# Two weight halves at a time in the first expert product of a one-core diffusion block

## What was changed

The loop over the halves goes in steps of two. TensorE does the wide matmuls of two halves one after the other, then the narrow ones of both. The waits go with them: the second half's `w_high` is waited for after four wide matmuls and not after eight matmuls; both `w_low` are waited for after eight wide ones. The first half's `w_free` is raised after twelve matmuls of the pair, where it was raised after eight; the second half's after sixteen, as before. The route stays behind the second half of a tile. Nothing changes on the other engines.

```diff
+            def wide_half(h):
+
+                for q in range(4):
+                    k = 4 * (h % 4) + q
+                    mm(PS[:, h // 4, :], w_hi[:, h % SPLIT, q * P:(q + 1) * P], h2[:, :, k, :], start=(k == 0),
+                       stop=False, skip_group_check=True)
+
+            def narrow_half(h):
+
+                for q in range(4):
+                    k = 4 * (h % 4) + q
+                    ins = mm(PS[:, h // 4, 0:T], w_lo[:, h % SPLIT, q * P:(q + 1) * P], h2_h[:, k, :], start=False,
+                             stop=(k == KT - 1), skip_group_check=True)
+                return ins
+
             def first_product(b0, n, routing=False):
                 with pe.Fori(b0, b0 + n) as b:
-                    for h in range(8):
+                    for h in range(0, 8, 2):
                         i = h // 4
                         pe.wait_ge(S["w_high"], 8 * b + (2 * U_U + h + 1))
                         if h % 4 == 0:
                             pe.wait_ge(S["sides_summed"], 2 * b + (i + 1))
-                        for q in range(4):
...
+                        wide_half(h)
+                        pe.wait_ge(S["w_high"], 8 * b + (2 * U_U + h + 2))
+                        wide_half(h + 1)
                         pe.wait_ge(S["w_low"], 8 * b + (2 * U_U + h + 1))
-                        for q in range(4):
...
-                        used(ins)
-                        if routing and h % 4 == 1:
+                        used(narrow_half(h))
+                        pe.wait_ge(S["w_low"], 8 * b + (2 * U_U + h + 2))
+                        used(narrow_half(h + 1))
+                        if routing and h % 4 == 0:
                             route(2 * b + (i - 2 * b0), i)
```

More of the change, by code:

```diff
@@ L1307, in first_product @@
                             pe.wait_ge(S["sides_summed"], 2 * b + (i + 1))
-                        for q in range(4):
-                            k = 4 * (h % 4) + q
-                            mm(PS[:, i, :], w_hi[:, h % SPLIT, q * P:(q + 1) * P], h2[:, :, k, :], start=(k == 0),
-                               stop=False, skip_group_check=True)
+                        wide_half(h)
+                        pe.wait_ge(S["w_high"], 8 * b + (2 * U_U + h + 2))
+                        wide_half(h + 1)
                         pe.wait_ge(S["w_low"], 8 * b + (2 * U_U + h + 1))
-                        for q in range(4):
-                            k = 4 * (h % 4) + q
-                            ins = mm(PS[:, i, 0:T], w_lo[:, h % SPLIT, q * P:(q + 1) * P], h2_h[:, k, :], start=False,
-                                     stop=(k == KT - 1), skip_group_check=True)
-                        used(ins)
-                        if routing and h % 4 == 1:
+                        used(narrow_half(h))
+                        pe.wait_ge(S["w_low"], 8 * b + (2 * U_U + h + 2))
+                        used(narrow_half(h + 1))
+                        if routing and h % 4 == 0:
                             route(2 * b + (i - 2 * b0), i)
```

## What the kernel has to compute

```
def one_chunk(args):
    hc, ic, gc = args
    u_sel = u[ic]
    act = jax.nn.gelu(jnp.einsum('cd,ced->ce', hc, u_sel))
    wts = (gc * act.astype(jnp.float32)).astype(v.dtype)
    return jnp.einsum('ce,ced->cd', wts, v[ic])
```

## Baseline

| | |
|---|---|
| time, median of 3 runs | 2080.51 us (2080.49 to 2080.63) |
| the profiled execution's own time | 2078.2 us |
| its span | 2076.4 us |
| TensorE matmul busy | 2040.4 us, 98% of the span |
| VectorE busy | 1708.3 us, 82% |
| ScalarE busy | 1170.1 us, 56% |
| wide matmuls of the first product (L1310) | 2048 |
| narrow matmuls of the first product (L1315) | 2048 |
| route passes (L1298) | 384, eight for each of 48 tiles |
| granted TensorE clock | 0.996 |

### Its profile

The page is one execution under the profiler, slowest core; times in us unless marked ns, Lnnn a source line. Parts: engine busy times, 40 slices in busy tenths (PEclk is TensorE's granted clock), DMA queues, the critical chain, the costliest instruction groups (busy, mean ns, idle before and its releaser), DMA issues.

```text
span 2076.4 us, 37339 instructions
## 1 busy us (share of the span) xinstructions
PE 2040.4 (98%) x11334; PEld 1725.8 (83%) x11334; DVE 1708.3 (82%) x3094; ACT 1170.1 (56%) x2324; POOL 308.2 (15%) x265
## 2 busy tenths in 40 slices
PE   6999999999999999999999999999999999999997
PEld 4578888668999988888888888888888888888886
DVE  4467777897778788888877888888789999989997
ACT  3332225676455555555565666666666666666666
POOL 0000000000000000000010211111355554323320
PEclk9999999999999999999999999999999999999999
DMA  9978787401768555555577644445799999999992
GB/s 387 408 264 304 279 286 278 156 1 36 278 247 314 190 183 181 192 187 187 190 276 258 217 162 162 162 162 187 260 354 372 371 358 356 352 355 363 388 352 98
DMA packets 161065, 524.90 MB, mean 253 GB/s; under 512 B 34992, under 2 KB 35808, under 8 KB 160352
## 3 DMA queue, kind: packets, MB, share of 16 engines
q1 hardware_dynamic: 123984, 452.63, 60.3%
q0 software_dynamic: 20576, 67.20, 9.3%
q10 hardware_dynamic: 16432, 4.19, 0.9%
HBM read 515.52 MB, written 8.39 MB: 252 GB/s over the span
## 4 chain that ended last, share of the span: by engine, by line
PE 92%; DVE 3%; DMA 2%; ACT 1%; issue 1%; DVEq 0%; SPq 0%; ACTq 0%
PE PS L944 23%; PE PS L1310 23%; PE PS L1315 12%; PE PS L1362 5%; PE PS L1367 5%; PE PS L1363 5%; PE PS L1366 5%; PE PS L1364 5%; PE PS L1298 2%; PE PS L1014 1%; DVE st L1622 1%; PE PS L1147 1%; PE PS L931 1%; DMA ada_t<-w_ada 1%; DMA raw<-stream 1%
## 5 line engine op out<-in xcount | busy, mean ns | idle before, releaser
L508 ACT ACTIVATE w_hi<-raw 128x512 fp32r<-128x512 f32 x1088 | 681.4, 630 | 651.8 <-PE PS L944 257.9
L1414 DVE TENSOR_TENSOR w_lo<-raw,w_hi 128x512 fp32r<-128x512 f32 x1088 | 731.3, 689 | 226.5 <-ACT w_hi L508 212.3
L1310 PE MATMUL PS<-h,w_hi 128*128 128x512 f32 x2048 | 562.9, 396 | 0.0
L1310 PEld LDWEIGHTS PS<-h,w_hi 128*128 128x128 f32 x2048 | 349.7, 189 | 46.6
L1315 PEld LDWEIGHTS PS<-h,w_lo 128*128 128x128 f32 x2048 | 313.7, 189 | 43.7
L1315 PE MATMUL PS<-h,w_lo 128*128 128x256 f32 x2048 | 325.4, 281 | 0.0
L1362 PE MATMUL PS<-w_hi,p_hl 128*128 128x512 f32 x512 | 199.5, 390 | 0.7 <-DVE p_hl L1999 0.6
L1363 PE MATMUL PS<-w_hi,p_hl 128*128 128x512 f32 x512 | 199.2, 389 | 0.0
L1366 PE MATMUL PS<-w_lo,p_hl 128*128 128x512 f32 x512 | 199.2, 389 | 0.0
L1367 PE MATMUL PS<-w_lo,p_hl 128*128 128x512 f32 x512 | 199.2, 389 | 0.0
L1364 PE MATMUL PS<-w_hi,p_hl 128*128 128x512 f32 x512 | 199.2, 389 | 0.0
(11 more groups left out here) (262 smaller groups left out, 3130.5 us busy)
## 6 DMA issues: line engine op xcount, KB each, us to landing
raw<-stream SPq DMA_DIRECT2D x544, 512.0 KB, 4.1
ada<-w_ada SPq DMA_DIRECT2D x112, 512.0 KB, 5.1
raw_far<-stream SPq DMA_DIRECT2D x104, 512.0 KB, 6.6
ada_t<-w_ada SPq DMA_DIRECT2D x64, 512.0 KB, 8.0
ada_u<-w_ada SPq DMA_DIRECT2D x16, 512.0 KB, 4.5
values_scratch<-A ACTq DMA_DIRECT2D x1, 2560.0 KB, 17.3
x_c<-x_ctx SPq DMA_DIRECT2D x1, 2048.0 KB, 7.7
x<-x_lat SPq DMA_DIRECT2D x1, 2048.0 KB, 15.1
```

What stands on the lines that cost most here:

```text
L508: nc.scalar.activation(w_hi[:, (2 * j + hf) % SPLIT, :], ring[:, j, hf * HALF:(hf + 1) * HALF], ACT.Copy).then_inc(S["w_high"], 1)
L1310: mm(PS[:, i, :], w_hi[:, h % SPLIT, q * P:(q + 1) * P], h2[:, :, k, :], start=(k == 0), stop=False, skip_group_check=True)
L1414: V_.tensor_tensor(w_lo[:, h % SPLIT, :], ring[:, h // 2 % RAW, at_:at_ + HALF], w_hi[:, h % SPLIT, :].bitcast(F32), ALU.subtract).then_in ...
```

## On the chip

Slower: a run takes 0.73% more time than it did.

The changed kernel takes 2096.57 us (median of 4 runs, 2093.08 to 2096.65) against 2080.50 us. The ratio is 1.0073, with a 95% interval of 1.0056 to 1.0091: slower by 16.1 us. Forecast were 2093.3 us and a range of 2087 to 2098. (The two profiled executions lie 18.3 us apart, since the one of the kernel before took 2.3 us less than its median.)

The account below looks back on a forecast made before the run. TensorE, busy nearly throughout, was taken to bound the kernel. Plain pairs -1.6, routed tiles +12.9 and edges +0.55 and +0.93 gave +12.8 us on 2080.5, so 2093.3 us, range 2087 to 2098.

Parts of the forecast that it names:

- Part one: TensorE's matmul spacing in 160 plain pairs: 2.80 us each instead of 2.81, -1.6 us in all; bounds -6.4 to +1.6.
- The rival of an order that costs nothing: Plain pairs stay at 2.81 us, spacing not depending on neighbours; 2094.9 us in all; chance 0.12.
- Part two: ScalarE's queue in 46 routed tiles: relu 0.22 us late for the route, period 6.77 against 6.49 us, +12.9 us.
- the sum: All terms added, over both products' edges, plain and routed tiles: +12.8 us.
- The second route without a gelu ahead: Second route of the first product: ScalarE's chain is 0.49 us shorter, more than it lacks, so no wait.
- Part three: Edges: first route waits +0.55 us longer, the second product's first matmul +0.93 us longer.
- What stays hidden: Other engines' waits: VectorE's tightest `w_lo` margin beside sorting falls from 1.01 to 0.08 us; counted nothing, up to 1 us.
- The rival of VectorE being late in 32 turns: Sorting turns of the scores: waits of 0.2 us each, +6.4 us, 2099.7 us in all; chance 0.08.
- What I said would show it: TensorE's waits: about 46 at the route, each some 0.2 us, ended by ScalarE's relu; routed tiles 6.77 us apart.

Follow-up runs that it names:

- Experiment 2: New order only in the 80 plain tiles, old order in routed tiles, against the kernel before: 2079.8 us, ratio 0.9999.
- experiment 1: New order only in the 48 routed tiles, old order in plain tiles, against the kernel before: 2097.9 us, ratio 1.0076.
- experiment 3: Changed kernel with ScalarE's gelu moved ahead of the third half's copy in routed tiles: 2079.8 us, 0.9998 of the kernel before.
- experiment 5: Changed kernel, but in routed tiles only the third and fourth half are taken together, the first two one by one: 2092.8 us (single run).
- experiment 7: Kernel before, old order, with two more ScalarE copies of 128 columns ahead of each square: 2086.0 us (single run).
- experiment 8: Changed kernel with two more ScalarE copies of 128 columns ahead of each square: 2114.5 us (single run).
- experiment 9: Changed kernel with the next tile's one-hot (square and relu) moved ahead of ScalarE's copy for the third half: 2079.2 us, 1.0000 of the kernel before.
- experiment 10: Kernel before with new order in plain tiles and routed tiles' first pair only, gelu ahead of the third copy: 2077.64 us, ratio 0.9988.
- experiment 6: Changed kernel, but in routed tiles only the first and second half, ahead of the route, are taken together: 2079.0 us (single run).
- experiment 4: Kernel before, old order, with the gelu moved ahead of the third copy in routed tiles: 2080.4 us.

## Looking back

### Why the prediction was right, and where its terms were off

**Part one (plain pairs, -0.01 us each).** Confirmed: a pair takes 2.793 us by the trace against 2.807, -0.014 us. The wide run settles as in the earlier trace rows: 1.84 us for eight. The narrow run was a little faster than the 0.96 us that I had assumed, 0.95, since its first step is short. For 160 pairs this would be -2.2 us; the stretch of the 160 shrank by 1.8 (451.48 to 449.67 us), and 0.23 us of the difference went at one place, told below. That my -1.6 lies so near is in part luck: I read a difference of a hundredth from rows rounded to a hundredth, and had the stall at that place at nothing. Experiment 2 shows the part alone.

**The rival of an order that costs nothing.** I had made it from the isolated spacing that the Trainium skill gives ("TensorE: Matmul & The Clock Gate", section "Back-to-back issue gap"), which depends on the number of columns alone. The trace does not agree: in plain tiles the order is worth 0.014 us per pair, in all kernels that have the new order there, and 512 columns settle at 227 ns and not at 216. It is small, and on its own would not show in the time.

**Part two (routed tiles, +0.28 us, 46 of them).** The mechanism is the one that experiments 1, 3, 5, 7, 8 and 9 show; the size was under-read, 12.9 us where 14.8 were measured. The whole of what lies where the change is came to +14.5 us against the +12.8 of the sum, so 1.7 of the 3.3 us between 2093.3 and 2096.6 are the forecast's own error. About 1.6 of the 1.9 us are 0.04 in every tile, with a median period of 6.81 us against 6.77. The term, step by step: eight wide after a route took 1295.09 - 1293.16 = 1.93 us (I had 1.92), the hand-off to the copy 0.04 (0.03), copy to gelu 0.54 (0.53), the relu 0.73 (0.72), square to relu 0.66 (0.65), but copy to square 0.52 (0.53). Most were read a hundredth low or less, from rows rounded to a hundredth, and a closed loop adds them all 46 times. The other 0.3 us are two single tiles that the forecast took to be like the rest. The first of the 46 took 7.09 us: in it 0.39 us, and not 0.09, passed from the gelu to `keep_side`, and no run here shows why. The last took 6.86, with a hand-off of 0.10 us to the copy. The two steps that came from other places, 0.09 from gelu to `keep_side` and 0.10 from relu to route, held. The second route without a gelu ahead did not wait, as said: first to second route is 6.54 us.

**Part three (edges, +0.55 and +0.93 us).** The wait at the first route grew from 0.5 to 1.1 us, that before the second product from 0.40 to 1.30, both as forecast; the last stretch grew by 0.99, as the last route's restart (0.07) is in it.

**What stays hidden.** The margin of `w_lo` beside the sorting was to shrink to 0.08 us at its tightest. There VectorE's `w_lo` for the second half of a pair, the first of three, now ends at about 754.30:

```profile
753.62 1.89 DVE L1426 TENSOR_TENSOR w_lo<-raw,w_hi 128x512 fp32r<-128x512 f32 x3
```

TensorE's group of narrow matmuls in which it is used is 0.10 us longer than the others (1.11):

```profile
753.88 1.21 PE L1312 MATMUL PS<-h,w_lo 128*128 128x256 f32 x8
```

So the cover was just used up, at this one place: the first weight load that needs this `w_lo` starts at 754.35. The pair with this group takes 2.93 us and the next one 2.89, against 2.79, so what I counted as nothing cost 0.23 us. In every other kernel whose plain tiles have the new order the same two pairs lose 0.19 to 0.24 us. The rival of VectorE being late in 32 turns did not come true.

**What I said would show it and did not.** I expected 46 waits of about 0.2 us in the list of TensorE's waits. They are there in time, but only one of them is in that list; the period of the routes and ScalarE's waits show them.

**What was no term.** 1.9 us of the +18.3 in the profiled spans lie before the first product, in a part of the program that is the same; 1.1 of them are there by 47 us, among the waits for the DMAs of `w_ada`. Another 1.9 us lie in the second product, as short waits at single places; this stretch took 583.0 us in the changed kernel, 582.1 in experiments 1 and 2, 581.4 to 581.9 in experiments 3, 5, 7, 8, 9 and 10, 584.1 in experiment 6, 581.1 in 4. It follows no edit that I can name, so I leave its cause open.

### What to carry to other kernels

An engine with idle time can still be the one that is late, when its queue mixes work released by the bottleneck with work that the bottleneck waits for: count, from the release that heads the queue to the last instruction that matters, every instruction between, and set that against the time that the bottleneck leaves. If a change moves a release later, look first for what can be done in the idle time ahead of the wait; here the move of one instruction took back the whole loss. And where such a loop closes, every hundredth in it is paid once per turn, so read its steps as means over many turns, and look at its first and last turn by themselves.

### What the runs showed of the hardware that I had not expected

Of both of these the prediction had one place each; that they repeat so evenly I had not expected. Matmuls of 512 columns do not take their settled spacing at once. After narrow matmuls, a route or a wait the first five to seven steps are 0.224 to 0.236 us (the very first one after a route or a wait 0.31), then 0.227, in the second product as in the first; unbroken ones of 256 columns come every 0.12 us. Two changes of width per two halves instead of four saved 0.014 us per pair in plain tiles, 0.013 in the pair ahead of a route (experiment 6), and cost 0.007 in the pair behind one (experiment 3 against 6). And a short wait costs more than its length: the eight passes of the route last 1.13 us after a wait and 1.06 without, 0.07 us on each restart, in the old order (experiment 7) as in the new.
